# The first layer's key and value panels taken step by step, with one modulation row tile per block

**Profile.** One profiled execution on the slowest core, in us unless ns is written; L12 is line 12 of the kernel. 1 busy time (PEld: TensorE's weight loads), 2 busy tenths in 40 slices (PEclk: granted clock), 3 DMA queues, 4 the chain that ended last, 5 costly groups with the idle time before them and its releaser, 6 DMA issues.

```text
span 3633.4 us, 43454 instructions
## 1 busy us (share of the span) xinstructions
PE 3488.7 (96%) x18351; PEld 2861.3 (79%) x18351; DVE 1875.3 (52%) x2616; ACT 1445.1 (40%) x1612; POOL 142.8 (4%) x82
## 2 busy tenths in 40 slices
PE   6999999899899999999999999999999999999997
PEld 2777777667787758887888888878998788888886
DVE  2433554532566655457554555464445575445545
ACT  3223334432445443444433443343343444334432
POOL 0000000000000000004000000040000050000000
PEclk8999999999999999999999999999999999999999
DMA  9433333244332255454555555545444445555553
GB/s 376 184 139 139 139 132 124 104 175 162 133 127 94 93 230 188 174 204 155 186 219 189 193 186 187 194 165 189 178 153 146 162 178 213 189 196 186 190 193 127
DMA packets 90493, 626.06 MB, mean 172 GB/s; under 512 B 10294, under 2 KB 11319, under 8 KB 17723
## 3 DMA queue, kind: packets, MB, share of 16 engines
q1 hardware_dynamic: 84752, 602.46, 45.0%
q10 hardware_dynamic: 5548, 20.83, 1.5%
HBM read 621.15 MB, written 2.10 MB: 172 GB/s over the span
## 4 chain that ended last, share of the span: by engine, by line
PE 90%; DVE 4%; ACT 2%; DMA 2%; issue 1%; ACTq 0%; DVEq 0%
PE PS L555 16%; PE PS L484 15%; PE PS L485 14%; PE PS L490 14%; PE PS L561 8%; PE PS L511 4%; PE PS L504 4%; PE PS L505 4%; PE PS L576 2%; PE PS L586 2%; DMA raw<-in_weights 2%; DVE wlo L1609 1%; PE PS L670 1%; PE PS L683 1%; ACT whi L1109 1%
## 5 line engine op out<-in xcount | busy, mean ns | idle before, releaser
L1609 DVE TENSOR_TENSOR wlo<-raw,whi 128x2048 fp32r<-128x2048 f32 (+1 forms) x484 | 1109.3, 2295 | 1165.9 <-ACT whi L1109 1155.7
L1109 ACT ACTIVATE whi<-raw 128x2048 fp32r<-128x2048 f32 (+1 forms) x484 | 911.9, 1886 | 1093.1 <-PE PS L490 635.8
L555 PE MATMUL PS<-xm,whi 128*128 128x512 f32 x2432 | 672.2, 398 | 14.8 <-DVE xm L1625 14.3
L555 PEld LDWEIGHTS PS<-xm,whi 128*128 128x128 f32 x2432 | 419.0, 190 | 74.7 <-DVE xm L1625 9.6
L561 PEld LDWEIGHTS PS<-xm,wlo 128*128 128x128 f32 x2432 | 375.8, 190 | 52.6
L484 PE MATMUL PS<-whi,hid_hi 128*128 128x512 f32 x1024 | 398.7, 389 | 0.0
L485 PE MATMUL PS<-whi,hid_lo 128*128 128x512 f32 x1024 | 398.4, 389 | 0.0
L561 PE MATMUL PS<-xm,wlo 128*128 128x256 f32 x2432 | 388.9, 282 | 0.0
L490 PE MATMUL PS<-wlo,hid_hi 128*128 128x512 f32 x1024 | 273.7, 389 | 0.0
L490 PEld LDWEIGHTS PS<-wlo,hid_hi 128*128 128x128 f32 x1024 | 192.2, 188 | 40.0
L485 PEld LDWEIGHTS PS<-whi,hid_lo 128*128 128x128 f32 x1024 | 192.3, 188 | 39.8
(11 more groups left out here) (328 smaller groups left out, 5015.8 us busy)
## 6 DMA issues: line engine op xcount, KB each, us to landing
raw<-in_weights SPq DMA_DIRECT2D x560, 1024.0 KB, 4.8
lnB<-in_ln ACTq DMA_DIRECT2D x4, 2048.0 KB, 9.1
raw<-in_weights SPq DMA_DIRECT2D x8, 768.0 KB, 4.1
X<-in_x ACTq DMA_DIRECT2D x2, 2048.0 KB, 16.1
X<-in_x ACTq DMA_DIRECT2D x4, 1024.0 KB, 15.9
raw<-in_weights SPq DMA_DIRECT2D x8, 512.0 KB, 3.7
raw<-in_weights SPq DMA_DIRECT2D x4, 640.0 KB, 3.9
out_x<-X SPq DMA_DIRECT2D x4, 512.0 KB, 3.1
```

The costliest lines, as they stand in the source:

```text
L555: mm(PS[:, b, :], high_of(n, f), x(4 * k + c).rearrange("p s t -> p (s t)"), start=(k == 0 and c == 0), stop=False, skip_group_check=True)
L1109: return f(dst, src, ACT.Copy)
L1609: v.tensor_tensor(wlo[:, n % NR, 0:w], raw[:, n % NR, 0:w], whi[:, m % NH, 0:w], ALU.subtract).then_inc(lo_done, 1)
```

**Starting point.**

| what | value |
|---|---|
| median time of three runs | 3628.7 us (3628.15 to 3638.37) |
| the profiled execution: time, span | 3635.08 us, 3633.4 us |
| TensorE busy over the span | 3488.7 us (96%) |
| VectorE, ScalarE busy | 1875.3 us (52%), 1445.1 us (40%) |
| chain that ended last, by engine | PE 90%, DVE 4%, ACT 2%, DMA 2% |
| mean granted TensorE clock | 0.982 |
| TensorE's longest waits | 18.5 us for the constants (one time), 14.3 us for `xm` (9), 11.9 us for `og_lo` (4), 10.4 us for the scaled `X` (one time), 9.1 us for weight tiles (6) |

**Task.**

```python
shift, scale, gate = split(silu(c) @ ada_w[i] + ada_b[i], 3)
h  = rmsnorm(x, norm_g[i]) * (1 + scale) + shift      # tokens; the context likewise, with its own shift and scale
q, k, v, gate = split(h @ swa_w_in)                   # k and v: one panel of 512 columns each
```

**Patch.** The ring puts a tile into the buffer whose former tile TensorE finished first, instead of buffer n % 5; how far ScalarE and VectorE may look ahead is worked out from that placement. SyncE loads the identity and the tokens `X` ahead of all weight tiles, where ScalarE's queue loaded them behind the constants. Squares and scaling of `X` come first on ScalarE and VectorE. TensorE takes panel 0, turns the first four token chunks, takes panel 4, turns the rest, takes panel 1, and then goes through eight steps, key and value tile in turn for each quarter of the width. Each (step, token block) product is closed in one of banks 0 to 3; the first quarter is copied out by ScalarE, the other three are added to it in SBUF by VectorE. In the first five steps one row tile of panels 5, 2, 6, 3, 7 comes behind each block. The diff is cut to its core.

```diff
+        self.place, self.round, self.before, self.done_at = [], [], [], []
+        self.lies, self.now = [None] * NR, 0
...
         n = len(self.order)
+        free = [(-1 if m is None else self.done_at[m], s) for s, m in enumerate(self.lies) if m is None or self.done[m]]
+        s = min(free)[1]
+        before = self.lies[s]
+        self.before.append(before)
+        self.place.append(s)
+        self.round.append(1 if before is None else self.round[before] + 1)
+        self.lies[s] = n
...
+    def used(self, n, done):
+        self.now += 1
+        self.done[n], self.done_at[n] = done, self.now
+
     def landed(self, n):
-        return n % NR, 16 * (n // NR + 1)
-
-    def ahead(self, look):
-
-        held = [n for n, d in enumerate(self.done) if d is None]
-        free = held[0] if held else len(self.order)
-        kept = [self.nth[n] for n in held if self.nth[n] is not None]
-        return min(len(self.order) - 1 + look, free + NR - 1), (kept[0] if kept else len(self.parted)) + NH - 1
+        return self.place[n], 16 * self.round[n]
+
+    def stand(self):
+        kept = [self.nth[n] for n, d in enumerate(self.done) if d is None and self.nth[n] is not None]
+        return len(self.order), self.now, (kept[0] if kept else len(self.parted)) + NH - 1
+
+    def ahead(self, stand, look):
+
+        taken, now, kept = stand
+        last = min(taken - 1 + look, len(self.order) - 1)
+        ready = (n for n in range(last + 1) if self.before[n] is not None and self.done_at[self.before[n]] > now)
+        return next(ready, last + 1) - 1, kept
...
+KV_ORDER = [(n, k) for k in range(4) for n in range(2)]
+ADA0_AT = [5, 2, 6, 3, 7]
...
-            pe.wait_ge(consts_in, 16 * 17)
-            turn(("rowsA",), 6, [rowsA[:]])
-            turn(("rowsB",), 7, [rowsB[:]])
...
-            columns_of(0)
-            columns_of(4)
-            columns_of(1)
-            columns_of(5)
+            def x_turned(lo, hi):
+                for c in range(lo, hi):
+                    turn(("xt", 0, c), (6, 7, 2, 3)[c % 4], [X[:, t, c * P:(c + 1) * P] for t in range(4)])
+
+            ada_row(0, 0, 4)
+            pe.wait_ge(ident_in, 16)
             pe.wait_ge(xn_ready, 4)
-            for c in range(KC):
-                turn(("xt", 0, c), 6 + c % 2, [X[:, t, c * P:(c + 1) * P] for t in range(4)])
-            columns_of(2)
-            columns_of(6)
-
-            def key_slot(b):
-                if b in (3, 7):
-                    columns_of(b)
-
-            rows_panel(("kv", 0), swa_kv_tiles(0), swa_x, (0, 1, 2, 3), slot=key_slot,
-                       before=lambda k: pe.wait_ge(h_ready, 4 * (k + 1)))
-            psum.look = 2
-            rows_panel(("kv", 1), swa_kv_tiles(1), swa_x, (4, 5, 6, 7), slot=lambda b: psum.mark(("kvslot", b)))
+            x_turned(0, 4)
+            ada_row(0, 4, 4)
+            pe.wait_ge(consts_in, 16 * 16)
+            turn(("rowsA",), 0, [rowsA[:]])
+            turn(("rowsB",), 1, [rowsB[:]])
+            ada_cols(0, 0, 5)
+            x_turned(4, 8)
+            ada_cols(0, 4, 5)
+            x_turned(8, 16)
+            kv = {}
+
+            def take_kv(m):
+                n, k = KV_ORDER[m]
+                kv[m] = ring.take(swa_kv_tiles(n)[k], True)
+
+            for k, T in enumerate(ada_tiles(0, 1)):
+                if k == 2:
+                    take_kv(0)
+                row_tile(("row", 0, 1), T, k, 4)
+
+            for m, (n, k) in enumerate(KV_ORDER):
+                pe.wait_ge(h_ready, 4 * (k + 1))
+                pe.wait_ge(hi_done, ring.nth[kv[m]] + 1)
+                for t in range(4):
+                    b = open_bank(("kv", n, k, t), t)
+                    for c in range(4):
+                        xh, xl = swa_x(4 * k + c, t)
+                        mm(PS[:, b, :], xh, high_of(kv[m], slice(c * PW, (c + 1) * PW)), start=(c == 0), stop=False)
+                        mm(PS[:, b, :], xl, high_of(kv[m], slice(c * PW, (c + 1) * PW)), start=False, stop=False)
+                    if t == 0:
+                        low(kv[m])
+                    for c in range(4):
+                        xh, _ = swa_x(4 * k + c, t)
+                        last = mm(PS[:, b, :], xh, low_of(kv[m], slice(c * PW, (c + 1) * PW)), start=False, stop=(c == 3))
+                    psum.mark(("kv", n, k, t))
+                    last.then_inc(bank_full[b], 1)
+                    if t == 3:
+                        used_with(kv[m], ("kv", n, k, t))
+                    if t == 1 and m < 6:
+                        ada_cols(0, ([1] + ADA0_AT)[m], 5)
+                    if t == 1 and m < 7:
+                        take_kv(m + 1)
+                    if m < 5:
+                        row_tile(("row", 0, ADA0_AT[m]), ada_tiles(0, ADA0_AT[m])[t], t, 4)
+                    if m == 6 and t == 1:
+                        psum.look = 2
+                    psum.mark(("kvslot", m, t))
...
+            sp.dma_start(ident[:], a["ident"]).then_inc(ident_in, 16)
+            for t in range(4):
+                sp.dma_start(X[:, t, :], a["x"][:, t, :]).then_inc(x_in[t], 16)
             for n, T in enumerate(ring.order):
-                if n >= NR:
-                    done, value = ring.done[n - NR]
-                    sp.wait_ge(done, value)
+                if ring.before[n] is not None:
+                    sp.wait_ge(*ring.done[ring.before[n]])
...
-            for t in range(2):
-                load(X[:, 2 * t:2 * t + 2, :], a["x"][:, 2 * t:2 * t + 2, :], x_in)
...
-            row_kept(0, 0)
-            row_kept(0, 4)
-            act.wait_ge(x_in, 32)
             for t in range(4):
                 need(act, ss_ready, t)
+                act.wait_ge(x_in[t], 16)
                 f(scr[:], X[:, t, :], ACT.Square, accum_out=ssq[:, t:t + 1]).then_inc(ss_ready, 1)
-            row_kept(0, 1)
-            row_kept(0, 5)
-            for c in range(KC):
+            row_kept(0, 0)
+            for c in range(4):
+                take(("xt", 0, c), xr[:, c, :], whole)
+            row_kept(0, 4)
+            for c in range(4, KC):
                 take(("xt", 0, c), xr[:, c, :], whole)
 
             def rows_high(c):
                 act.wait_ge(mod_done, c + 1)
                 high(("h", c), h_hi[:, c, :], xr[:, c, :])
 
-            for c in range(0, 4):
+            for c in range(4):
                 rows_high(c)
-            row_kept(0, 2)
-            for c in range(4, 8):
-                rows_high(c)
-            row_kept(0, 6)
             part_to(len(ring.order), 0)
-            for c in range(8, 12):
-                rows_high(c)
-            row_kept(0, 3)
-            part_to(len(ring.order), 1)
-            row_kept(0, 7)
-            part_to(len(ring.order), 2)
-            for c in range(12, 16):
-                rows_high(c)
-            for t in range(4):
-                take(("kv", 0, t), QS[:, t, :], whole)
-            for t in range(4):
-                take(("kv", 1, t), V0[:, t, :], whole)
+            for m, (n, k) in enumerate(KV_ORDER):
+                if m < 6:
+                    row_kept(0, ([1] + ADA0_AT)[m])
+                if n == 1 and k < 3:
+                    for c in range(4 * k + 4, 4 * k + 8):
+                        rows_high(c)
+                for t in range(4):
+                    if k == 0:
+                        take(("kv", n, 0, t), (QS, V0)[n][:, t, :], whole)
+                    if t == 1:
+                        part_to(len(ring.order), m + 1)
...
-            dve.wait_ge(consts_in, 16 * 17)
+            dve.wait_ge(ss_ready, 4)
+            rsqrt(4, (slice(0, 4), ssq[:], D, EPS))
+            for t in range(4):
+                v.tensor_scalar(X[:, t, :], X[:, t, :], hrs[:, t:t + 1], None, ALU.mult).then_inc(xn_ready, 1)
+            dve.wait_ge(consts_in, 16 * 16)
...
-            columns(0, 1)
-            columns(0, 5)
             modulated(0, 4)
-            modulated(4, 8)
-            columns(0, 2)
-            columns(0, 6)
             low_to(len(ring.order), 0)
-            modulated(8, 12)
-            columns(0, 3)
-            low_to(len(ring.order), 1)
-            columns(0, 7)
-            low_to(len(ring.order), 2)
-            modulated(12, 16)
...
-            low_to(*psum.ahead[("kv", 0, 3)])
+            def key_added(n, k, t):
+                b = full(("kv", n, k, t))
+                x = (QS, V0)[n][:, t, :]
+                kept(("kv", n, k - 1, t))
+                v.tensor_tensor(x, x, PS[:, b, :], ALU.add).then_inc(bank_free[b], 1)
+
+            for m, (n, k) in enumerate(KV_ORDER):
+                if m < 6:
+                    columns(0, ([1] + ADA0_AT)[m])
+                if n == 1 and k < 3:
+                    modulated(4 * k + 4, 4 * k + 8)
+                for t in range(4 if m < 7 else 0):
+                    if t == 2 - 2 * n:
+                        low_to(len(ring.order), m + 1)
+                    if k:
+                        key_added(n, k, t)
```

(56 more changed lines are left out.)

**Effect.** About level: a run takes 0.44% less time than it did.

The changed kernel takes 3615.68 us (median of five runs, 3610.93 to 3622.47), beside 3630.05 us for the kernel before in the same comparison (five runs, 3628.15 to 3638.37). The ratio is 0.9956, with a 95% interval of 0.9938 to 0.9973: 0.44% faster, about 14 us of the median. The profiled execution took 3622.47 us.

A forecast was written before the change was run, and what follows sets the result against it. Weight stream and order of work bind first, TensorE after the first key product: 49 + 87 + 20 + 5 + 9 = 170 us against 199; 3628.7 - 29 is about 3600 us, range 3584 to 3616 us.

The forecast's parts named there:

- The new placement of tiles in the ring: Behind the query panel's start: choosing ring buffers by which tile finished first gives perhaps 1 us.
- What bounds the beginning: Up to the query panel: weight stream and order of work bind, not TensorE's arithmetic; DMA saturated at 418 and 421 GB/s.
- The gain behind it: After the query panel's start: little changes, since TensorE's waits there are for VectorE and ScalarE, not for weight tiles.
- The first key product: At the beginning: 18.3 MB in at about 47 us, plus 1.9 us for the high part, gives a start at 49 us.
- The clock: At the first block: 2 us added for a lower clock.
- The steps: After the first key product: blocks 87 us, row tiles 20, columns some 5, lower clock and new waits 9.
- A row tile between two blocks: In the key and value steps: twenty row tiles at 1.0 us each take 20 us.
- The waits: In the value steps: 7 us for new waits, as VectorE modulates and makes a low part before adding the first block.
- The sum: Up to the query panel: 170 us against 199, so it starts 29 us sooner and the kernel takes about 3600 us.

**Why the prediction was right in its direction and half right in its size.**

**The main cause.** The kernel is faster because the weight stream of the first layer's modulation now runs while TensorE multiplies keys and values: one modulation tile (row tile) behind each block, a block being the product of one key or value tile with one group of 128 tokens. When all eight modulation panels were put back ahead of those products, with every other part of the change kept, the query panel started at 196.55 us instead of 183.8, against 199.05 us before the change, and the ratio to the kernel before was 0.9985 instead of 0.9956. That undoes 12.75 of the 15.3 us. Loading the tokens ahead of all weight tiles matters beside it: with them late again the query panel started at 191.8 us, 8.0 us behind the changed kernel. The two losses, each measured by undoing one part, overlap and don't add up. The new placement of tiles in the ring, put alone into the kernel before, gave a ratio of 0.9990 (0.9981 to 1.0000), where the prediction had 1 us for it; the query panel started no sooner (201.75 us).

**What bounds the beginning: right.** The step was that the weight stream and the order of the work bind up to the query panel, not arithmetic. From 20 to 60 us the kernel before moved 418 and 421 GB/s, and with all panels ahead the engines moved 422 GB/s from 60 to 100 us with TensorE waiting. Once changed, the kernel was held up to its first key product by the order of the work, and not by the stream. The Trainium skill's page "HBM Reference" (Specifications (TRN2)) puts a core that streams alone at about 425 GB/s; these windows agree.

**The gain behind it: right.** The step was that nothing of weight changes after the query panel's start. That part took 3436.9 us in the profiled execution, against 3434.35 before, and in four more kernels between 3430 and 3437.5 us. The difference has no part of the gain in it. The whole gain is at the start of the query panel; the scatter of what follows is about half as large.

**The first key product: the step that failed.** The prediction put it at 49 us, from 18.3 MB at 420 GB/s and 1.9 us for a high part, and held that turning and modulating the tokens "should fit beside this stream". It came at 59.1 us. The stream was in at about 50 us: constants and tables came to 1.41 MB and not 0.5, which is 2 us more. Then 9 us passed instead of 1.9, and for about five of them the stream stood still with full buffers (21 GB/s from 50 to 55 us). Twelve of the sixteen chunks of the tokens were turned only behind the last row tile of the second modulation panel (panel 4), which started at 38 us, though the scaled tokens had been ready since 27.6 us and TensorE waited for tiles in between. Sixteen such instructions took 3.52 us, at the lower clock level (granted clock 0.50 from 42 to 46 us), against 8.5 us for 64 of them where they ran one behind the other at the upper level (1.00 from 28 to 38 us). With the turns put ahead of panel 4, the first key product came at 53.7 us, and it waited for a landing tile. The clock has a share in this. From 38 to 52.5 us it was granted at 0.56; by the durations of the same instructions at the upper level in these kernels, an estimate, the work of 12.6 us that stood there would have taken 7.2. No run keeps the order and changes the clock, so how the 9 us divide between the two is open. So 49 us was a bound of the stream alone, low by several microseconds, and it wasn't reached because the order of the program made a chain, at the lower clock, out of work that has room beside the stream.

**The steps: 121 us forecast, 124.7 us measured.** 32 blocks at 2.72 us are 87 us, as forecast. A row tile between two blocks costs more than its 1.0 us: the blocks stand 3.95 us apart (74.32 and 78.27 us in the chain) instead of 2.72, so it takes 1.23 us, and twenty of them 24.6 us instead of 20. This term was mis-sized by 4.6 us. The waits were forecast at 7 us, from VectorE doing modulation and a low part ahead of the addition that frees bank 0, the PSUM bank of a step's first block; they came to 5.9 us, 1.2 behind the fourth, 4.5 behind the sixth of the eight steps, and 0.2 for a low part. The mechanism was right, and its cure confirms it: with the first block added before the modulation the waits for the bank vanished, and the steps took 120.1 us. One part of it was left out: before it modulated, VectorE waited 8.0 and 6.8 us for the columns of the next panel, which come only in the middle of the step. With all panels ahead VectorE kept its order, the columns were there, and no bank came late.

**The clock: sized about right in the steps, missed ahead of them.** 2 us were set aside for a lower clock at the first key block. That block ran at the upper level (granted clock 1.00, products 0.23 us apart). In the steps the lower level cost about 1.7 us at another place: the block behind the wait of 4.5 us took 4.5 us instead of 2.72, at a granted clock of 0.64. The larger cost, an estimated 5 us, fell ahead of the first key product, as said above. Over the whole beginning, TensorE ran at a mean of 0.95 of its full 2.4 GHz up to the query panel, against 0.90 over the longer stretch of the kernel before, and its 771 matmuls were busy 150.4 us instead of 156.1. So some 6 of the 15.3 us are the same work done in less busy time at a higher clock. It goes with the shorter waits; no run separates the two. The Trainium skill's page "TensorE: Matmul & The Clock Gate" (What's actually happening) says that the array is gated to 1.2 GHz when idle; with all panels ahead, after waits of up to 3.1 us for single row tiles, the first key products were issued 0.43 us apart at a granted clock of 0.50, and about 0.23 us apart from 111 us on, at 1.00. That agrees as far as the lower level goes, though TensorE was not idle there: from 98 to 104 us it was busy for 2.87 of 6 us.

**The sum.** 10.1 us at the start and 3.7 us in the steps are the 13.8 us by which the query panel came later than the forecast 170 us. The gain at that place is 15.3 us and not 29. The time forecast was 3600 us; 3615.68 us lies at the very edge of its range, which ended at 3616. With the turns put ahead of panel 4, and the first block of the two value steps added before the modulation, the query panel started 10.1 us sooner (173.7 us) and the kernel took 3606.05 us, beside 3635.32 us for the kernel before: a ratio of 0.9917.

**What to carry to other kernels.**

Where loads bind one stage and arithmetic the next, taking pieces of the first between pieces of the second can end the waiting for loads (here TensorE waited for no tile once the key products had begun), but only once the second can begin: count the serial work between the last thing that must land and the first product that covers the stream, and place it where TensorE waits for tiles anyway. When the load engines fall silent in a stage that you took for bound by them, look at who holds the buffers. Let an engine that frees a bank do that before longer work that nobody needs as soon, above all before work that must itself wait.

**What the runs showed of the hardware.**

TensorE's granted clock was 0.68 from 60 to 80 us in the kernel with all panels ahead, with 14.94 us of 20 shown busy, where row tiles and columns stood between waits of 0.4 to 2.8 us. The row tile at 72.15 us took 1.98 us there; between key blocks of the changed kernel one takes 1.00 us. So a row tile moved into the dense stretch was also done faster. And a row tile inserted between two blocks lengthened the sequence by 1.23 us, 0.23 us more than its own share of the chain. In the changed kernel the granted clock was 0.56 from 38 to 52.5 us, with 14.44 of 14.5 us shown busy, behind a stretch (31.4 to 38 us) with 3.17 of 6.6 us busy and no wait over 1.6 us.
